# Where the products of 32 gates stand among attention and recurrence: half pieces at 64 places, or whole pieces at 32

## The chip, the cores and the metric

The kernel runs on one core of a Trainium2 chip. Five engines work from queues of their own and meet through semaphores: TensorE (PE in the profile, its weight loads PEld), VectorE (DVE), ScalarE (ACT), GpSimd (POOL) and SyncE (SP), which here does nothing but issue transfers. The metric is the time of one execution on the device in microseconds, the median of a few runs; lower is better.

## The reference

The model is a first block of two layers and then a second block of one. The change touches the first block, in both layers alike. A layer normalises the residual stream, projects it, mixes it in four branches (three attentions and a gated recurrence in two directions), weighs each branch by a gate, adds, projects, and runs a feed-forward part. Cut to what matters:

```python
for l in range(DEPTH):                                   # DEPTH = 2
    u = rms_norm(h, ln_mix[l])
    (aq, ak, av, bq, bk, bv, cq, ck, cv, dq, dzf, dzb, di, dg, gz) = split_in(u @ w_in[l])
    y_a = windowed_sink_attention(...)                   # branch a: keys within 128, a sink
    y_b = axial_rope_attention(...)                      # branch b: rotary, all keys
    y_c = differential_attention(...)                    # branch c: two softmaxes subtracted
    y_d = hgrn2_bidirectional(dq, dzf, dzb, di, dg, ...) # branch d: the recurrence
    gate = sigmoid(gz).reshape(Bn, L, N_BRANCH, D_MODEL)
    merged = sum(gate[:, :, n] * (y @ w_branch[l, n]) for n, y in enumerate((y_a, y_b, y_c, y_d)))
    h = h + merged @ w_out[l]
    ...                                                  # feed-forward
```

There are 528 tokens (16 learned ones and 512), the width is 1024, and `gz` has 4096 columns, so the gates are the largest projection of the mixing part: 32 pieces of 128 columns each.

## The kernel before

Products with fp32 weights are made from three products of halves: `multiply` (L397) issues hi x hi, lo x hi and hi x lo. A weight piece is loaded by SP into one of three raw slots, split into its high part by ACT (`split_scalar`, L482) and its low part by POOL (`split_pool`, L495); both run three pieces ahead of the use (`AHEAD = 3`).

**The gates' products.** They depend on `u` alone, so they may stand anywhere before the branches are merged. Twenty pieces stand among the attention's work, twelve among the recurrence's. A piece g is computed in two halves s of 264 tokens, each half 8 x 3 = 24 matmuls into a PSUM bank of its own, 6 or 7 (`gate_tensor`, L455). ACT copies each half from PSUM into one of two buffers (`gate_scalar`, L470); this marks the bank empty. After the second half ACT goes on, in the same queue, with the split of piece g + 3:

```python
    ac.activation(m["raw_gate"][:, g % 2, a:b], k.view(key, P, 0, b - a), ACT.Copy).then_inc(*k.read(key))
    if s:
        split_scalar(k, k.index[("gate", l, g), 0] + AHEAD)
```

The split waits for the load of that piece. SP's queue holds, for each piece in order: wait until ACT has copied both halves of piece g, store its buffer to HBM (`gate_store_sync`, L430), load piece g + 3 (`weights_sync`, L409). So ACT's split stands behind ACT's own eviction, SP's store and SP's load. POOL's list of splits is written out separately (`gates_pool`, L933) and does not depend on the places of the gates.

**The order.** Each engine walks the same list of turns and issues its own part of each turn, so the list fixes the order within every engine's queue, and semaphores do the rest. `attention_turns` (L999) makes the list of the attention: one stream for branch c, one for branches a, with the rotary preparation of b, and then b; `alternate` (L134) takes a unit from each in turn. A group of a branch passes through `scores` (PE; DVE or, for b, ACT takes them from PSUM), `softmax` (DVE finds the largest, ACT takes exponentials), `normalise` (DVE; for a ACT adds the sink's exponential) and `values` (PE transposes the weights, DVE and ACT copy them back, PE multiplies by the values). `rope` is the rotary turn: DVE squares and sums, ACT takes logarithm and exponential, DVE rotates, PE transposes. `turn_branch` transposes a finished branch. `recurrence_turns` (L1540) alternates fifteen `level` turns (DVE and ACT make factors for the next level, PE multiplies in 64-wide blocks, DVE copies the result by a mask) with eight `state` turns (PE transposes, ACT or DVE copies, PE multiplies, DVE updates a state). Turns such as `softmax`, `normalise` and `sub_norm` give PE nothing to do.

`with_gates` (L146) then puts the gates between the turns. Before the change it counts all turns, deals the halves out evenly over the list, and puts the eviction of a half (`gate_out`) right behind the product of the next half. So in the attention a half piece follows on every four or five turns, and in the recurrence one follows on each turn.

The rows of the trace name lines of helpers: L185 is any matmul, L188 any transpose on PE, L191 any ACT operation, L194, L197, L200, L206, L209, L212 and L215 operations of DVE or POOL, L221 any transfer. The tiles tell them apart: `psum<-uT_hi,weights_hi` and its two companions are a gate's product, `yT<-psum` with 264 columns is the eviction of a half, `weights_hi` is ACT's split, `weights_lo` POOL's, `score_ab` and `score_c` are scores, `probT_ab` and `probT_c` transposed weights of the attention, `metaT` the same for the 16 learned tokens.

Of the kernel before, what the change touches and what calls it, by code (L numbers as in the profile page):

```python
# [142 lines left out]
                yield unit  # L143


def with_gates(turns, first, last):  # L146


    halves = [(g, s) for g in range(first, last) for s in range(2)]
    out, n = [], 0  # L150
    for i, turn in enumerate(turns):
        out.append(turn)
        while n < len(halves) and (i + 1) * len(halves) >= (n + 1) * len(turns):
            out.append(("gate", *halves[n]))
            if n:
                out.append(("gate_out", *halves[n - 1]))
            n += 1
    return out + [("gate_out", *halves[-1])]


class Silent:
# [837 lines left out]
def attention_turns():  # L999


    def differential():
        yield from kind_units("c")
        yield [("sub_norm", "c"), ("turn_branch", "c")]

    def windowed_then_rotary():
        yield from alternate(kind_units("a"), ([("rope", i)] for i in range(NT)))
        yield [("turn_branch", "a")]
        yield from kind_units("b")
        yield [("turn_branch", "b")]  # L1010

    turns = [x for unit in alternate(differential(), windowed_then_rotary()) for x in unit]
    return with_gates(turns, 0, GATES_EARLY)
# [526 lines left out]
def recurrence_turns():  # L1540
    levels = ([("level", i)] for i in range(len(STEPS) + 1))
    states = ([("state", step)] for step in range(len(MARCH)))
    return with_gates([x for unit in alternate(levels, states) for x in unit], GATES_EARLY, GATES)
# [2379 lines left out]
```

How the kernel before makes its waits and increments, by code:

```python
    def wait_ge(self, semaphore, value):  # L178
        if self.engine is None or self.reached.get(semaphore.name, 0) >= value:
            return
        self.reached[semaphore.name] = value
        self.engine.wait_ge(semaphore, value)
# [226 lines left out]
def weights_sync(k):  # L409
    sp = k.sp
    stream = k.t["stream"]
    for i, (key, part, n, w, at) in enumerate(k.pieces):
        if i >= RAW_SLOTS and k.pieces[i - RAW_SLOTS][0][0] == "gate":
            gate_store_sync(k, *k.pieces[i - RAW_SLOTS][0][1:])
        if (key, part) in INVERSE_BEFORE:
            inverse_sync(k, k.second, INVERSE_BEFORE[(key, part)])
        if i >= RAW_SLOTS:
            old = i - RAW_SLOTS
            if not k.whole(old):
                sp.wait_ge(*k.at("weight_lo", old))
            elif k.issue:
                sp.wait_ge(*k.used(old))
        source = stream[at:at + P * n * w].rearrange("(p c) -> p c", p=P)
        sp.dma_start(k.raw(i), source).then_inc(*k.up(f"landed_{i % RAW_SLOTS}", i, step=16))
        if i >= 2 and k.pieces[i - 2][0][0] == "branch":
            gate_load_sync(k, *k.pieces[i - 2][0][1:])
# [2 lines left out]
def gate_store_sync(k, l, g):  # L430
    sp = k.sp
    sp.wait_ge(*k.emptied(("gate", l, g, 1)))
    sp.dma_start(k.t["scratch_gate"][g], k.mixers[l]["raw_gate"][:, g % 2, :]).then_inc(
        *k.up(f"gate_stored_{g % 2}", l, g, step=16))
# [2 lines left out]
def gate_load_sync(k, l, br, b):  # L437
# [1 line left out]
    for mark in k.ends(("recurrence", l)):  # L439
        sp.wait_ge(*mark)
    sp.wait_ge(*k.at(f"gate_stored_{g % 2}", l, g))
    if g >= GATES_IN:
```

## Time and profile before

| | us |
|---|---|
| median of 3 runs | 4933.22 (4921.31 to 4942.25) |
| the profiled execution's own time | 4926.24 |
| its span, first to last instruction | 4924.7 |
| attention, first layer | 477.74 |
| attention, second layer | 472.02 |
| recurrence, first layer | 145.28 |

The profile is of one execution. Times are in microseconds from the start of the span unless marked ns. An engine's busy time is the union of its instructions; matmuls are pipelined and their ends are modelled, so PE's busy time is an upper bound of its work. The granted clock (PEclk) is the mean share of full speed that the chip let PE have: it has two levels, 1.2 and 2.4 GHz, so 0.50 means 1.2 GHz throughout and 1.00 means 2.4 GHz throughout. A bracket at the end of a timeline row gives the idle time of the engine just before it and what ended that.

### The profile page before, as it was taken

The numbers are of one execution on the slowest core, as the hardware profiler recorded it, in microseconds if no ns is written. First come the engines' busy times: TensorE is split into PE (matmuls) and PEld (weight loads), VectorE is DVE, ScalarE is ACT, GpSimd is POOL, SyncE is SP. The second block draws the span as 40 slices with busy tenths as digits, with TensorE's granted clock in tenths as the row PEclk, the third lists the DMA queues.
The fourth block names the chain that finished last, engine by engine and source line by source line (L and its number), as shares of the span: only waits on it lengthen the run. The fifth ranks groups of instructions, "written<-read, shape, count | busy, mean of one in ns | idle before, by whom it ended". The sixth has DMA issues, their size and how long they took to land. (4 is left out here: it accounts for less than half of the span.)

```text
span 4924.7 us, 54244 instructions
## 1 busy us (share of the span) xinstructions
PE 4092.6 (83%) x22548; PEld 3313.0 (67%) x22548; DVE 1434.2 (29%) x2514; ACT 1387.9 (28%) x2351; POOL 1289.4 (26%) x1172
## 2 busy tenths in 40 slices
PE   5699879769997689879779998558989979796998
PEld 4477668759976467668759974136777665575776
DVE  1333235420000343235420000233334332123641
ACT  2223232332212223332333210222343331223222
POOL 3111021244533111021245531002212310333553
PEclk9777788889998778789889999768988979998999
DMA  5011011232323011111232324400100001231332
GB/s 173 21 37 40 26 59 53 86 110 82 91 77 99 21 39 40 33 59 52 80 116 74 91 77 146 143 30 20 32 18 18 20 18 48 73 98 52 90 91 77
DMA packets 141905, 321.23 MB, mean 65 GB/s; under 512 B 47897, under 2 KB 59545, under 8 KB 141401
## 3 DMA queue, kind: packets, MB, share of 16 engines
q1 hardware_dynamic: 122160, 279.24, 18.8%
q10 hardware_dynamic: 19500, 38.52, 2.3%
q8 instruction: 179, 2.93, 0.2%
q14 instruction: 66, 0.54, 0.0%
HBM read 288.10 MB, written 33.92 MB: 65 GB/s over the span
## 5 line engine op out<-in xcount | busy, mean ns | idle before, releaser
L194 POOL TENSOR_TENSOR weights_lo<-weights,weights_hi 128x1024 fp32r<-128x1024 f32 (+1 forms) x422 | 906.0, 2148 | 2395.6 <-ACT weights_hi L191 2395.6
L185 PE MATMUL psum<-uT_hi,weights_hi 128*128 128x264 f32 x2816 | 881.9, 313 | 48.1 <-issue 20.1
L185 PE MATMUL psum<-uT_hi,weights_lo 128*128 128x264 f32 x2816 | 861.4, 306 | 0.0
L185 PE MATMUL psum<-uT_lo,weights_hi 128*128 128x264 f32 x2816 | 856.8, 304 | 0.0
L191 ACT ACTIVATE weights_hi<-weights 128x1024 fp32r<-128x1024 f32 (+1 forms) x422 | 404.9, 960 | 1115.9 <-PE psum L185 812.3
L185 PEld LDWEIGHTS psum<-uT_hi,weights_hi 128*128 128x128 f32 x2816 | 594.9, 211 | 90.8 <-issue 60.6
L185 PEld LDWEIGHTS psum<-uT_hi,weights_lo 128*128 128x128 f32 x2816 | 595.7, 212 | 0.0
L185 PEld LDWEIGHTS psum<-uT_lo,weights_hi 128*128 128x128 f32 x2816 | 593.0, 211 | 0.0
L185 PE MATMUL psum<-hT,weights 128*128 128x512 f32 (+1 forms) x736 | 268.6, 524 | 7.0 <-DVE hT L194 5.9
L185 PE MATMUL psum<-weights_hi,middle_hi 128*16 128x512 f32 (+1 forms) x616 | 244.9, 398 | 11.3 <-POOL middle_lo L194 11.3
L185 PE MATMUL psum<-weights_hi,middle_lo 128*16 128x512 f32 (+1 forms) x616 | 244.6, 397 | 0.0
L185 PE MATMUL psum<-weights_lo,middle_hi 128*16 128x512 f32 (+1 forms) x616 | 244.1, 396 | 0.0
L185 PEld LDWEIGHTS psum<-hT,weights 128*128 128x128 f32 x736 | 141.3, 195 | 125.4 <-issue 117.9
L185 PE MATMUL psum<-weights_hi,uT_hi 128*128 128x512 f32 (+3 forms) x400 | 151.7, 379 | 66.8 <-POOL uT_lo L194 35.5
L191 ACT ACT_TABLE_LOAD x120 | 154.0, 1283 | 105.0 <-PE psum L185 60.8
L194 DVE TENSOR_TENSOR middle_work<-middle_work,psum 128x528 f32<-128x528 f32 x44 | 31.0, 704 | 494.2 <-PE psum L185 494.2
L185 PE MATMUL psum<-qkT 32*128 32x512 f32 (+6 forms) x480 | 151.9, 449 | 6.4 <-ACT tok L191 2.0
L185 PE MATMUL psum<-u2T_hi,weights_hi 128*128 128x512 f32 x352 | 140.6, 400 | 14.9 <-POOL weights_lo L194 7.7
L194 DVE TENSOR_TENSOR h<-h,psum 128x512 f32<-128x512 f32 (+1 forms) x40 | 27.4, 686 | 427.7 <-PE psum L185 427.7
L185 PE MATMUL psum<-weights_hi,uT_lo 128*128 128x512 f32 (+3 forms) x400 | 151.9, 380 | 0.0
L185 PE MATMUL psum<-weights_lo,uT_hi 128*128 128x512 f32 (+3 forms) x400 | 150.7, 377 | 0.0
L185 PEld LDWEIGHTS psum<-weights_hi,middle_hi 128*16 128x16 f32 (+1 forms) x616 | 108.4, 176 | 48.1 <-POOL middle_lo L194 12.2
(420 smaller groups left out, 6977.7 us busy)
## 6 DMA issues: line engine op xcount, KB each, us to landing
weights<-in_stream SPq DMA_DIRECT2D x443, 512.0 KB, 3.7
scratch_gate<-yT SPq DMA_DIRECT2D x64, 264.0 KB, 2.1
gate<-scratch_gate SPq DMA_DIRECT2D x64, 264.0 KB, 3.5
scratch_h<-h ACTq DMA_DIRECT2D x16, 512.0 KB, 5.0
weights<-in_stream SPq DMA_DIRECT2D x64, 128.0 KB, 3.0
h<-scratch_h ACTq DMA_DIRECT2D x12, 512.0 KB, 5.4
scratch<-scratch_row ACTq DMA_DIRECT2D x8, 528.0 KB, 11.5
bias_c<-scratch ACTq DMA_DIRECT2D x8, 464.0 KB, 5.0
```

Source lines behind the costliest of these rows:

```text
L185: return self.engine.matmul(*a, **k) if self.engine else SILENT
L191: return self.engine.activation(*a, **k) if self.engine else SILENT
L194: return self.engine.tensor_tensor(*a, **k) if self.engine else SILENT
```

## The change

`with_gates` counts only turns that give PE work (`ON_TENSOR`). A piece's two halves are put together at one place, at odd multiples of the spacing; its two evictions (and with them the split, the store and the load behind them) are put together at the even multiples, halfway to the next piece. In the attention the whole pieces thus stand every nine or ten of PE's turns, with the evictions four or five turns behind them. In the recurrence the order becomes level, whole piece, state, two evictions, level, and from level 9 on, where there are no states left, two levels stand between pieces. Nothing else is changed, and all the rest of the turns keep their order.

```diff
--- before.py
+++ after.py
@@ -143,19 +143,24 @@
                 yield unit
 
 
+ON_TENSOR = {"scores", "values", "rope", "turn_branch", "level", "state"}
+
+
 def with_gates(turns, first, last):
 
 
-    halves = [(g, s) for g in range(first, last) for s in range(2)]
-    out, n = [], 0
-    for i, turn in enumerate(turns):
+    count = sum(turn[0] in ON_TENSOR for turn in turns)
+    marks = []
+    for n, g in enumerate(range(first, last)):
+        marks.append((2 * n + 1, [("gate", g, s) for s in range(2)]))
+        marks.append((2 * n + 2, [("gate_out", g, s) for s in range(2)]))
+    out, done = [], 0
+    for turn in turns:
         out.append(turn)
-        while n < len(halves) and (i + 1) * len(halves) >= (n + 1) * len(turns):
-            out.append(("gate", *halves[n]))
-            if n:
-                out.append(("gate_out", *halves[n - 1]))
-            n += 1
-    return out + [("gate_out", *halves[-1])]
+        done += turn[0] in ON_TENSOR
+        while marks and done * 2 * (last - first) >= marks[0][0] * count:
+            out += marks.pop(0)[1]
+    return out + [x for _, unit in marks for x in unit]
 
 
 class Silent:
```

Two stretches of the list as they come out, in the attention (`scores b,2,3` is the fourth score of group 2 of branch b) and in the recurrence:

```
before: values c,5,0 | values a,3,1 | values c,5,1 | values a,3,2 | gate 10,0 | gate_out 9,1 | softmax c,6 | scores c,7,0 | values a,3,3 |
        scores c,7,1 | gate 10,1 | gate_out 10,0 | softmax a,4 | normalise a,4 | values a,4,0 | scores c,7,2 | values a,4,1 | gate 11,0 | gate_out 10,1
after:  values c,5,0 | values a,3,1 | gate 10,0 | gate 10,1 | values c,5,1 | values a,3,2 | softmax c,6 | scores c,7,0 | values a,3,3 |
        gate_out 10,0 | gate_out 10,1 | scores c,7,1 | softmax a,4 | normalise a,4 | values a,4,0 | scores c,7,2 | values a,4,1 | gate 11,0 | gate 11,1
before: level 1 | gate 21,0 | gate_out 20,1 | state 1 | gate 21,1 | gate_out 21,0 | level 2 | gate 22,0 | gate_out 21,1 | state 2
after:  level 1 | gate 21,0 | gate 21,1 | state 1 | gate_out 21,0 | gate_out 21,1 | level 2 | gate 22,0 | gate 22,1 | state 2
```

## Rows read from the trace of the kernel before

**Rows 1.** The page, its first part: busy time of each engine, share, instructions.

```profile
PE 4092.6 (83%) x22548; PEld 3313.0 (67%) x22548; DVE 1434.2 (29%) x2514; ACT 1387.9 (28%) x2351; POOL 1289.4 (26%) x1172
```

**Rows 2.** Busy time by stretch: length, then PE, PEld, DVE, ACT, POOL, PEclk, DMA.

```profile
162.36:640.10 477.74, 398.81 (x2082) 315.89 (x2081) 168.62 (x319) 136.47 (x324) 44.82 (x19) 0.74 0.10 32
757.42:902.70 145.28, 140.51 (x1137) 134.39 (x1136) 83.86 (x217) 36.57 (x62) 22.74 (x11) 0.91 0.18 56
1653.10:2125.12 472.02, 393.66 (x2081) 311.49 (x2081) 168.72 (x319) 136.59 (x324) 44.85 (x19) 0.75 0.10 33
```

**Rows 3.** The same view of the first layer's forty half pieces in attention.

```profile
260.96:264.14 3.18, 3.18 (x26) 3.04 (x25) 2.21 (x4) 0.76 (x3) 0.00 (x0) 1.00 0.02 5
...
302.22:307.87 5.65, 5.65 (x26) 5.41 (x25) 3.51 (x5) 2.94 (x8) 2.37 (x1) 0.50 0.00 0
...
496.80:501.07 4.27, 4.27 (x27) 4.23 (x27) 2.12 (x4) 0.00 (x0) 0.00 (x0) 0.71 0.00 0
508.07:513.41 5.34, 5.34 (x25) 5.12 (x24) 2.84 (x3) 2.32 (x7) 0.00 (x0) 0.55 0.00 0
...
sum 176.64, PE 176.64 PEld 171.15 DVE 48.45 ACT 46.26 POOL 16.11; mean PE 4.42 PEld 4.28 DVE 1.21 ACT 1.16 POOL 0.40
```

**Rows 4.** The same view, sum of the second layer's forty.

```profile
sum 173.32, PE 173.31 PEld 168.13 DVE 49.92 ACT 46.35 POOL 16.15; mean PE 4.33 PEld 4.20 DVE 1.25 ACT 1.16 POOL 0.40
```

**Rows 5.** Timeline, eight matmuls of the values at either clock: start, us, engine.

```profile
315.63 1.97 PE L185 MATMUL psum<-tok,probT_c 128*128 128x64 f32 x8
...
325.48 1.10 PE L185 MATMUL psum<-tok,probT_c 128*128 128x64 f32 x8
```

**Rows 6.** Waits of the first attention: in total, times, longest us.

```profile
ACT weights_hi L191 <- DMA weights<-in_stream: 82.3, 19, 5.6
```

**Rows 7.** Timeline, an eviction and what follows.

```profile
333.71 0.37 ACT L191 ACTIVATE yT<-psum 128x264 f32<-128x264 f32 x1
...
338.12 1.06 ACT L191 ACTIVATE weights_hi<-weights 128x1024 fp32r<-128x1024 f32 x1 [4.04 <-DMA weights<-in_stream]
...
339.25 2.34 POOL L194 TENSOR_TENSOR weights_lo<-weights,weights_hi 128x1024 fp32r<-128x1024 f32 x1 [33.57 <-ACT weights_hi L191]
339.30 2.31 DVE L194 TENSOR_TENSOR stat_ab<-stat_ab 128x4 f32<-128x4 f32 x1 [3.09 <-ACT stat_ab L191]
...
342.43 0.66 PE L185 MATMUL psum<-tok,metaT_ab 16*128 16x64 f32 x2 [5.82 <-DVE probT_ab L206]
```

**Rows 8.** Groups of PE in the first attention: busy, mean ns, idle before.

```profile
L188 PE MATMUL psum<-ident,score_c 128*128 128x128 f32 (+3 forms) x100 | 16.7, 331 | 13.7 <-DVE score_c L200 13.7
...
L188 PE MATMUL psum<-ident,tok 128*128 128x128 f32 x12 | 3.5, 432 | 26.7 <-DVE tok L194 26.7
```

**Rows 9.** Timeline, waits of PE in the first attention.

```profile
225.45 0.90 PE L188 MATMUL psum<-ident,tok 128*128 128x128 f32 x3 [6.39 <-DVE tok L194]
...
415.42 1.04 PE L188 MATMUL psum<-ident,score_ab 128*16 128x128 f32 x8 [1.47 <-ACT score_ab L191]
...
517.13 2.30 PE L188 MATMUL psum<-ident,score_c 128*16 128x128 f32 x10 [3.72 <-DVE score_c L200]
...
575.01 1.09 PE L188 MATMUL psum<-ident,score_ab 128*128 128x128 f32 x4 [4.82 <-ACT score_ab L191]
```

**Rows 10.** Timeline, PE and DVE in the first recurrence.

```profile
774.78 0.68 PE L185 MATMUL psum<-recurrent,tail_turned 128*128 128x128 f32 x4 [0.61 <-DVE tail_turned L206]
...
872.69 2.46 DVE L194 TENSOR_TENSOR level_eq<-rec_q,level_eq 128x640 f32<-128x640 f32 x1 [0.89 <-ACT level_eq L191]
...
879.01 0.83 DVE L194 TENSOR_TENSOR level_eq<-rec_q,level_eq 128x640 f32<-128x640 f32 x1
...
885.33 3.62 PE L185 MATMUL psum<-level_eq,level_k 64*128 64x64 f32 x32
...
889.78 1.49 DVE L194 TENSOR_TENSOR level_k<-rec_k,rec_k 128x1280 f32<-128x1280 f32 x1
```

**Rows 11.** Busy time of a half piece in the recurrence, as rows 3.

```profile
781.97:786.68 4.71, 4.71 (x27) 4.69 (x26) 1.31 (x5) 1.06 (x1) 1.99 (x1) 0.64 0.17 67
```

## The prediction, made before the change was run

> **What bounds the kernel now.** I read the page's shares first, then the busy time by stretch, then in the two stretches that the change touches the rows of the gates' products, the waits, and the timeline.
>
> TensorE (PE) is busy 83% of the whole span, twice what any other engine but its own weight loads shows [rows 1]. The change reorders work in four stretches alone: attention and recurrence of the first layer, 477.74 and 145.28 us, and of the second, 472.02 and a recurrence like the first's [rows 2]. In attention PE is busy 398.81 of 477.74 us, so it waits 79 us, at a mean granted clock of 0.74: 48% of the stretch, or 229 us, at 2.4 GHz, the rest at 1.2. In the recurrence it is busy 140.51 of 145.28 us at 0.91. So a layer is PE's queue, run in its written order; what the change can move is the clock under that queue and the waits between its pieces.
>
> The products first. A half piece is 24 matmuls of 264 columns. It takes 3.18 us where the clock is 1.00 throughout and 5.65 us where it is 0.50 throughout; most are mixed, as 4.27 us at 0.71 [rows 3]. Twelve of the first layer's forty rows stand at 1.00, five at 0.50, and 23 see the clock rise inside. The forty sum to 176.64 us (mean 4.42), in the second layer to 173.32 [rows 3, 4]. Weighing each of the forty by its clock, 65 us of them ran at 2.4 GHz; 229 - 65 = 164 us at 2.4 lie in the other work, about 4.1 us for each half piece and 5.9 for each of the 28 that began below full clock.
>
> **The change, part by part.** No instruction, byte or wait is added or dropped. POOL's list and the order of SP's queue are untouched; DVE's list is the same. PE gets 20 + 12 whole pieces of 48 matmuls a layer instead of 40 + 24 halves, and ACT's two evictions of a piece, which were at two neighbouring places, stand together, halfway to the next piece.
>
> *Products.* A mixed half of length d and clock c spent 2(1-c)d at 1.2 GHz before the rise: 2.5 us for the row at 0.71; the rows at 0.50 had no rise in 5.65 us. Middle: 4.1 us. A whole piece does 4.1 / 0.235 = 17 matmuls slowly (5.65 / 24 = 0.235 us each) and 31 at 3.18 / 24 = 0.1325: 8.2 us. If 17 of 20 start cold, twenty take 17 x 8.2 + 3 x 6.4 = 159 us: 14 to 18 less than now, I take **-14** a layer. Ends: rise after 2.5 us, 149 us (-26); after 6 us, 180 us (+5).
>
> *Other work in attention.* Each rise also gives fast time to the attention work behind it, and there will be 17 to 20 rises instead of 28. Same fast time: 0. At 5.9 us for each of 20 pieces, 118 instead of 164. I take the middle, 141: 23 us less, of which PE is busy three quarters (17 us); eight matmuls of the values take 1.10 us fast and 1.97 slow, 1.8 times [rows 5], so those 17 us cost 0.8 x 17 = **+14**; at 118 us it is +27.
>
> *The moved stores.* This is the change's hidden wait. Behind ACT's second eviction stands, in the same queue, the split of the weights three pieces on, and those land only after SP has seen the eviction, issued the store and then the load: in attention ACT stands 82.3 us in 19 such waits [rows 6], 4.04 us in the one shown. Two evictions, wait and split hold ACT 0.37 + 0.37 + 4.04 + 1.06 = 5.8 us; POOL's half of the split (2.34 us) then also slows a small DVE operation to 2.31 us, and PE waited 5.82 us for the chain [rows 7]. Now the hold begins where PE starts a half piece (4.4 us of cover); four of PE's waits, some 16 us, still come from it. After the change it begins midway between pieces, where PE's next turns want ACT: exponentials, the copies of transposed probabilities, the rotary logarithms.
>
> I walked PE's new order from piece to piece with the durations above. PE's waits now are mostly transposes of the tokens after the rotary turns (26.7 us), and of the scores (13.7 for branch `c` alone) [rows 8]. **Longer, from the hold:** the third rotary turn, whose exponentials and logarithm now stand behind it, 4.9, and the fourth 1.2; pieces 3 and 4, values that want ACT's copy, 2.5 each; 6, the same, 3.4; 9, like the 5.82 us row, 3.5; 10, exponentials of `a`'s last group, 4.3; 12, score copies for a bank, 2.4; 15, the norm of branch `c`, 3.0; five others together 2.2. Sum 29.9. **Longer, from a product no longer in between:** the last group of `c` waits 3.72 us after a half piece of 5.34, and would wait 9.0 (+5.3); `a`'s last group waits 1.47 after one of 3.18 (+3.2); values of `c` behind piece 6, +1.8 [rows 3, 9]. Sum 10.3. **Shorter, since a whole piece now stands in the chain:** the last rotary turn, 6.39; values of `b`, two such rows as 4.82, 9.5 together; the 5.82 us; small ones 4.7. Sum 26.4. Net **+14**; ends -20 (the hold costs nothing new at any place, with a little more of the rest covered) and +34 (little of the shorter list comes true).
>
> *Recurrence.* A level is 3.62 us of PE, a state 1.4 us with a wait of 0.61 for its copy [rows 10]. Now half pieces stand between level and state; afterwards state and level, and from level 9 on two levels, are adjacent. The clock falls now after a level in four of the first eight, and the half piece behind it takes 4.71 us at 0.64 [rows 11]; with 5 us of such small matmuls in a row I expect it in six or seven: 2.5 more falls x 1.5 us (4.71 against 3.18) = 4, and 2 more in the pairs of levels. DVE does, after a state, its updates (1.3 us), two differences and two products of 0.83 each, and copies (2.7). The products wait for ACT's exponentials, which now stand behind the hold, and collide with POOL's split (2.46 us instead of 0.83 [rows 10]); DVE ends about 12 us after the state, PE wants it after 3.6 + 6.4 + 0.4 = 10.4: 1.6 us late in each second state, less where the clock fell: 3. The last level needs DVE's sum of keys, finished at 891.27 us, 2.3 after the level before it, and the half piece that hid this is gone: 2.3. Sum **+11**; ends +4 (falls and lateness nearly as now) and +17.
>
> *Sum.* Per layer -14 + 14 + 14 + 11 = +25; two layers +50. The profiled run took 4926.24 us (span 4924.7 and 1.5 around it): 4976. The median of the runs is 4933.22, 7 us higher, within their own spread; between 4976 and 4983 I put **4980**.
>
> **A rule against it.** The rows show that the clock rises inside a half piece or just behind it and is mostly lost before the next [rows 3]. The Trainium skill, TensorE: Matmul & The Clock Gate, section "HAM oscillation — how this bites in real kernels", says that work cut into short bursts pays the return to full clock at every burst and should be run in fewer, longer ones. By that rule this change helps; what it would give here is the second rival. The trace agrees for the products; that the work behind them loses by it is my reading.
>
> **The rivals.**
>
> 1. *The hold stays covered.* If ACT reaches the moved evictions early, or PE late, the 29.9 us fall away and the 5 us of the recurrence that hang on ACT and DVE: 25 - 35 = -10 a layer, 4906 us: not slower. It decides once PE's waits in attention come to less than 79 - 11 = 68 us. For it: most holds now cost PE nothing. Against: those sit beside half a piece. Chance 0.20, half of it just inside the 0.5%.
> 2. *The clock pays.* Pieces rise early (-26), the work behind keeps its 164 us (0), the recurrence has no more falls (+5), waits +14: -7 a layer, 4912. It shows as a granted clock in attention of 0.78 or more. Against: half as many places from which a rise can spread. Chance 0.17, mostly inside the 0.5%.
> 3. *Every hold is paid.* All 20 at 5.8 us are 116, 16 of them paid already: 100 where I count 30, so +95 a layer, 5116. Against: at pieces 2, 5, 7, 8, 16, 17 I find nothing waiting. Chance 0.06.
> 4. *It does not do what it says*, and PE's order hardly moves the time: 4926. PE runs its queue in order, so only if all the terms cancel. Chance 0.02.
>
> **How the numbers follow.** My forecast has 0.55. A measurement of this kernel tells about 0.5%, 25 us, from no change: faster means below 4908, slower above 4958. Of the forecast 0.53 lies above, 0.02 within; rival 3 adds 0.06: slower 0.59. Rivals 1 and 2 give 0.14 below and most of the rest within: same 0.27. For the range, the four ends taken together half as far as they reach (they are unlikely to fall all on one side) give about -33 and +29 a layer around +25: 4910 to 5034, rounded to **4908 to 5030**, which takes in most of rivals 1 and 2 and leaves rival 3 out.
>
> **What would show it.** Right: whole pieces of about 8 us; attention stretches of about 491 us with 90 us or more of waits, PE waiting for ACT or DVE within 6 us of an eviction's end, at pieces 0, 4, 6, 9, 10 and 15; no wait before the last rotary turn and before `b`'s third and fourth group; granted clock near 0.74; recurrence of 156 us with a wait before the last level. Wrong: attention under 470 us, a clock over 0.78, or waits under 68 us.

## The result and the profile after

The changed kernel takes 5010.38 us (median; 4997.75 to 5024.24) beside 4927.27 us of the kernel before in the same comparison (4916.76 to 4942.25): a ratio of 1.0167, 95% interval 1.0123 to 1.0211. It is slower, as forecast, by 83 us where I had forecast some 50; 5010 lies inside the range, in its upper part. The profiled execution took 5001.52 us with a span of 5000.0, 75.3 more than the one before.

PE is busy 30 us longer although it does the same instructions; the other 45 us are new waits. The page of after, its first part, as [rows 1]:

```profile
PE 4122.5 (82%) x22548; PEld 3324.8 (66%) x22548; DVE 1455.1 (29%) x2514; ACT 1384.9 (28%) x2351; POOL 1289.9 (26%) x1172
```

To compare stretch with stretch I take bounds that hold the same instructions in both kernels. Attention goes from the rotary turn of the learned tokens to the first product of the recurrence's projections; it is some 12 us longer than in [rows 2], 2 at the start and 10 at the end, where the kernel before has a half piece and a wait. The recurrence goes from the first level to the end of the last one. Busy time by stretch, columns as in [rows 2], first of before, layer by layer, then of after:

```profile
160.12:650.12 490.00, 405.33 (x2110) 320.50 (x2110) 169.25 (x321) 138.54 (x327) 44.96 (x20) 0.74 0.11 35
750.65:896.66 146.01, 141.24 (x1129) 135.02 (x1129) 86.96 (x224) 37.39 (x63) 22.00 (x10) 0.89 0.18 56
1650.89:2135.24 484.35, 400.07 (x2110) 315.99 (x2110) 169.35 (x321) 138.66 (x327) 44.98 (x20) 0.75 0.11 35
2235.51:2381.47 145.96, 141.19 (x1129) 134.97 (x1129) 86.98 (x224) 37.31 (x63) 22.04 (x10) 0.89 0.17 56
```

```profile
157.38:670.97 513.59, 411.75 (x2110) 315.88 (x2110) 171.21 (x321) 138.92 (x327) 45.51 (x20) 0.69 0.10 33
770.37:929.96 159.59, 152.11 (x1129) 145.88 (x1129) 97.51 (x225) 36.35 (x63) 22.90 (x11) 0.81 0.16 51
1687.10:2200.47 513.37, 409.83 (x2109) 313.68 (x2110) 171.46 (x321) 139.09 (x327) 45.23 (x20) 0.70 0.11 33
2299.64:2459.13 159.49, 152.04 (x1129) 145.98 (x1129) 97.57 (x225) 36.33 (x63) 22.91 (x11) 0.81 0.16 51
```

The four stretches are 23.6, 13.6, 29.0 and 13.5 us longer, 79.7 together; everything else gives 4.4 back. The granted clock fell in all four. The same view of the whole pieces in attention (two of the first layer's, its sum, and the second layer's sum), which answers to [rows 3, 4]:

```profile
157.81:166.43 8.62, 8.62 (x50) 8.48 (x50) 0.21 (x1) 0.00 (x0) 0.00 (x0) 0.67 0.01 2
...
601.06:607.19 6.13, 6.13 (x51) 5.99 (x50) 1.23 (x3) 5.38 (x12) 2.40 (x1) 1.00 0.03 11
...
sum 156.56, PE 156.56 PEld 154.38 DVE 23.62 ACT 29.68 POOL 13.72; mean PE 7.83 PEld 7.72 DVE 1.18 ACT 1.48 POOL 0.69
...
sum 154.76, PE 154.76 PEld 152.59 DVE 21.79 ACT 28.40 POOL 12.69; mean PE 7.74 PEld 7.63 DVE 1.09 ACT 1.42 POOL 0.63
```

So one attention splits into three terms: the products (these sums), PE's other work (its busy time less the products) and PE's waits (the stretch less the busy time).

| us, one attention | first layer, before | after | difference | second layer | forecast |
|---|---|---|---|---|---|
| products | 176.6 | 156.6 | -20.1 | -18.6 | -14 |
| other work | 228.7 | 255.2 | +26.5 | +28.3 | +14 |
| waits of PE | 84.7 | 101.8 | +17.2 | +19.3 | +14 |
| sum | 490.0 | 513.6 | +23.6 | +29.0 | +14 |

The clock accounts for all of the second term. By the records of the granted clock in the two traces, PE did 130.3 us of the first layer's other work at 2.4 GHz and 98.4 us at 1.2 GHz before, 98.2 and 156.9 us after. With 1.97 us of slow time for 1.10 of fast [rows 5], that is 185 us of work at 2.4 GHz before and 186 after: the same work, more of it at the slow clock.

### The profile page after: what moved, and what is told of

Its sections match the earlier page's. It is cut to its first block and busy times, and to the rows that moved or that the text cites. A ratio compares the mean times of both kernels' runs of the same rounds, so it can differ in the third digit from the quotient of the medians.

```text
span 5000.0 us, 54244 instructions
## 1 busy us (share of the span) xinstructions
PE 4122.5 (82%) x22548; PEld 3324.8 (66%) x22548; DVE 1455.1 (29%) x2514; ACT 1384.9 (28%) x2351; POOL 1289.9 (26%) x1172
## 5 line engine op out<-in xcount | busy, mean ns | idle before, releaser
L190 PE MATMUL psum<-uT_hi,weights_hi 128*128 128x264 f32 x2816 | 865.1, 307 | 48.1 <-POOL weights_lo L199 18.1
L190 PE MATMUL psum<-uT_hi,weights_lo 128*128 128x264 f32 x2816 | 850.7, 302 | 0.0
L190 PE MATMUL psum<-uT_lo,weights_hi 128*128 128x264 f32 x2816 | 846.0, 300 | 0.0
L190 PEld LDWEIGHTS psum<-uT_hi,weights_hi 128*128 128x128 f32 x2816 | 583.8, 207 | 69.4 <-issue 39.8
L190 PEld LDWEIGHTS psum<-uT_hi,weights_lo 128*128 128x128 f32 x2816 | 584.4, 208 | 0.0
L190 PEld LDWEIGHTS psum<-uT_lo,weights_hi 128*128 128x128 f32 x2816 | 581.8, 207 | 0.0
L190 PE MATMUL psum<-qkT 32*128 32x512 f32 (+6 forms) x480 | 176.2, 509 | 6.4 <-ACT tok L196 2.0
```

The costliest lines, as they stand in the source:

```text
L190: return self.engine.matmul(*a, **k) if self.engine else SILENT
```

## The experiments

Theory: whole pieces leave fewer places at which the clock can rise, so that the attention's other work runs slower (**places**), and beside that the moved evictions make ACT stand still where PE wants it (**hold**). The rival: the other work is slow because of the new waits, which break the clock (**waits**); then both terms have one cause. The table gives the first layer's attention for every run, by the same three terms; the second layer's other work is within 6 us of it in every run. The clock is the mean granted clock of the stretch, and rises are the times that it goes from 1.2 to 2.4 GHz there, counted in the trace. Worked out as above, the other work comes to 182 to 187 us at 2.4 GHz in every row, so its differences are the clock's throughout. The expectations were written with wider bounds: 232 and 257 us of other work in them answer to 229 and 255 here, and the 576.8 us in e1 and the 446 in e9 take in the projections behind the attention.

| kernel | ratio to before (95%) | products | other work | waits | clock | rises |
|---|---|---|---|---|---|---|
| before | 1 | 176.6 | 228.7 | 84.7 | 0.74 | 29 |
| after | 1.0167 (1.0123 to 1.0211) | 156.6 | 255.2 | 101.8 | 0.69 | 18 |
| e1, second store at the next piece | 1.0103 (1.0081 to 1.0126) | 156.9 | 261.0 | 87.6 | 0.70 | 19 |
| e2, split apart | 1.0067 (1.0042 to 1.0093) | 154.6 | 254.9 | 81.5 | 0.70 | 18 |
| e3, halves, stores halfway | 1.0084 (1.0062 to 1.0107) | 168.4 | 220.8 | 101.8 | 0.76 | 27 |
| e4, quarters (79 of 80 inside) | 0.9969 (0.9948 to 0.9991) | 178.4 | 228.0 | 75.8 | 0.77 | 22 |
| e5, halves, split apart | 0.9866 (0.9845 to 0.9887) | 170.4 | 213.6 | 73.8 | 0.79 | 26 |
| e6, a half again halfway | 1.0426 (1.0400 to 1.0451) | 234.2 | 228.9 | 117.1 | 0.75 | 29 |
| e7, as e3, split apart | 1.0020 (1.0006 to 1.0035) | 178.1 | 226.6 | 83.9 | 0.74 | 28 |
| e8, whole, places exchanged | 1.0327 (1.0310 to 1.0344) | 160.1 | 279.6 | 110.9 | 0.65 | 20 |
| e9, halves shifted (39 of 40) | 0.9947 (0.9931 to 0.9964) | 171.7 | 222.4 | 81.6 | 0.75 | 28 |
| e10, e9 and e5 (39 of 40) | 0.9823 (0.9789 to 0.9857) | 168.2 | 215.4 | 69.3 | 0.77 | 24 |

**e1: whole pieces, the second store begun at the next piece.**

```diff
-        marks.append((2 * n + 1, [("gate", g, s) for s in range(2)]))
-        marks.append((2 * n + 2, [("gate_out", g, s) for s in range(2)]))
+        behind = [("gate_out", g - 1, 1)] if n else []
+        marks.append((2 * n + 1, [("gate", g, 0)] + behind + [("gate", g, 1)]))
+        marks.append((2 * n + 2, [("gate_out", g, 0)]))
+    marks.append((2 * n + 2, [("gate_out", g, 1)]))
```

> Whole pieces at the places of the change, the first eviction still halfway; the second eviction, and with it the split, the store and the load behind it, is moved to the next piece, behind its first half on ACT's list, so that the hold of ACT begins where PE starts half a piece, as in the kernel before. My theory (places): the attention's other work is slow because only 20 places can raise the clock, and the hold costs waits beside that. Then PE's waits in an attention fall by about 25 us and the other work stays near 257 us with about 20 rises: attention from rotary turn to the recurrence's projections near 552 us (576.8 now), the whole about 4955 us. Rival (waits): the clock falls because of the waits; then the other work returns to about 232 us with them, and the whole to about 4910 us. Rival (no hold): the moved hold costs nothing; 5010 us.

It took 4979.21 us. Attention and the sum of its products:

```profile
157.17:662.62 505.45, 417.86 (x2110) 317.94 (x2110) 161.54 (x321) 139.80 (x327) 45.10 (x20) 0.70 0.10 33
...
sum 156.89, PE 156.88 PEld 153.98 DVE 15.58 ACT 35.57 POOL 28.52; mean PE 7.13 PEld 7.00 DVE 0.71 ACT 1.62 POOL 1.30
```

The waits fell to 87.6 us, 14 less (I had expected 25), and the other work did not follow them: 261.0. That is the theory's kind of outcome, with less of the hold gone than I had thought (4979 us lies midway between my 4955 and the 5010 of a hold that costs nothing), and it speaks against the rival.

**e2: the split apart.** ACT's split leaves `gate_scalar` and stands behind the next whole piece as a turn of its own; evictions, stores and loads stay where the change puts them.

```diff
-    if s:
-        split_scalar(k, k.index[("gate", l, g), 0] + AHEAD)
...
-        marks.append((2 * n + 1, [("gate", g, s) for s in range(2)]))
+        marks.append((2 * n + 1, [("gate", g, s) for s in range(2)] + [("gate_split", g - 1)] * (n > 0)))
...
```

> As the changed kernel, but ACT's split of the weights three pieces on no longer stands right behind the second eviction: it stands behind the next whole piece on ACT's list, when the load has landed. Evictions, stores and loads stay halfway. Theory of places: the 80 us of ACT standing still for the weights in an attention are gone, PE's waits fall by about 25 to 30 us a layer, the other work stays near 257 us: about 4950 us. Rival of waits: other work returns to about 232 us too: about 4905 us. If the longer waits come only from the products that no longer stand between (the 10.3 us of the prediction and more), 5000 us or above.

It took 4962.43 us. Attention, the sum of its products, the recurrence, and ACT's waits for the weights in the attention (total, times, longest):

```profile
157.89:648.82 490.93, 409.48 (x2109) 313.23 (x2110) 164.80 (x321) 139.13 (x327) 45.07 (x20) 0.70 0.11 35
...
sum 154.59, PE 154.59 PEld 152.21 DVE 19.82 ACT 31.15 POOL 23.09; mean PE 7.73 PEld 7.61 DVE 0.99 ACT 1.56 POOL 1.15
...
749.13:910.19 161.06, 153.76 (x1129) 147.79 (x1129) 84.52 (x225) 38.06 (x63) 23.25 (x11) 0.80 0.16 50
...
ACT weights_hi L196 <- DMA weights<-in_stream: 16.9, 5, 4.8
```

In the changed kernel the same wait is 85.2 us in 20 times. With the hold gone PE waits 81.5 us, below the 84.7 of the kernel before, and the other work stands at 254.9, as in the changed kernel (255.2), with the same 18 rises. **The slow other work does not come from the waits.** It also prices the hold: 20.4 us in this layer, 22 in the other. The recurrence is no shorter for it, 161.06 us against 159.59: its loss is not the hold. With the hold gone the first attention takes 490.9 us, 1 more than before the change, so there the faster products and the slower other work nearly cancel; most of the 33 us by which this run is still longer than the kernel before lies in the two recurrences, 15 in each.

**e3: half pieces as before, evictions halfway.**

```diff
+    for n, half in enumerate(halves):
+        marks.append((2 * n + 2, ("gate", *half)))
+        marks.append((2 * n + 3, ("gate_out", *half)))
...
```

> Half pieces at the 64 places of the kernel before; only the evictions, with split, store and load, are moved to halfway between two half pieces. Theory of places: PE's waits rise, as the hold now begins without a product beside it, by about 15 to 25 us in an attention, while the number of rises (about 30) and the other work (232 us) stay as before: about 4965 us. Rival of waits: with the waits the clock falls too, the other work goes to 250 us or more: about 5000 us. If the hold is covered at any place: 4927 us.

It took 4969.94 us. Attention, its products, the recurrence:

```profile
160.39:651.42 491.03, 389.19 (x2110) 306.68 (x2110) 171.61 (x321) 138.82 (x327) 44.94 (x20) 0.76 0.11 35
...
sum 168.36, PE 168.36 PEld 163.12 DVE 49.04 ACT 34.63 POOL 15.09; mean PE 4.21 PEld 4.08 DVE 1.23 ACT 0.87 POOL 0.38
...
751.25:916.59 165.34, 151.34 (x1129) 144.79 (x1129) 89.33 (x224) 37.19 (x63) 22.05 (x10) 0.83 0.15 49
```

This is e2 turned round: the waits of the changed kernel (101.8) with the many places of the kernel before, and the other work is fast, 220.8. The two runs separate the terms from both sides. The hold costs 17 us in an attention here as well; that attention is nevertheless only 1 us longer than before, because products and other work ran 16 us faster, which I had not expected, and the recurrence lost 19.

**e4: quarters.** `gate_tensor` issues 12 matmuls at a place instead of 24, at twice as many places.

> The kernel before with every half piece dealt out in two quarters of 12 matmuls, at 80 places in an attention and 48 in a recurrence; evictions behind the next half as before. Theory of places: more places spread the fast clock further, other work falls below 220 us in an attention, the whole to about 4885 us, as long as a quarter can raise the clock. If a quarter is too short for that, the rises fall below 25 in an attention, the products of an attention go to 200 us or more, and the whole to 4980 us or above. Rival of waits: about 4927 us.

It took 4916.45 us. Attention and its products:

```profile
156.46:638.53 482.07, 406.31 (x2097) 310.33 (x2098) 166.22 (x321) 138.75 (x327) 44.88 (x20) 0.77 0.11 35
...
sum 178.35, PE 178.34 PEld 165.26 DVE 69.23 ACT 36.88 POOL 10.14; mean PE 2.26 PEld 2.09 DVE 0.88 ACT 0.47 POOL 0.13
```

The theory's gain did not come. Twice the places gave 22 rises instead of 29, as I had expected of quarters that mostly fail to raise the clock (six of the 22 fall inside a quarter, the rest behind one), but the products were not slow for it (178.4), since a fast stretch lasted longer (11.6 us on average, 8.2 before), and the other work stayed at 228.0; the waits fell by 9 us. So more places give nothing by themselves, and the number of rises does not order the runs either (e10 has 24 and faster other work than the kernel before with 29). My theory is narrowed to this: what counts is the time at 2.4 GHz that the products leave to the other work, the rises times their length, and twenty places gave less of it. The rival named the time best, 4927 us, though not its reason: other work did not follow the waits here either.

**e5: half pieces as before, the split apart**, one half piece behind the eviction (`gate_split` of piece g - 1 at the second half of piece g).

> The kernel before with one thing changed: ACT's split of the weights three pieces on stands one half piece later on ACT's list than the eviction whose store and load it waits for, so that ACT no longer stands still for the load (82 us in 19 waits in an attention before). Theory of the hold: the four of PE's waits that came from it (some 16 us) and the 5.75 us at the end of an attention go, clock and places as before: 15 to 20 us a layer less, about 4893 us. Rival: behind the hold the next chain is as late, or the clock gives it back; 4915 us or more.

It took 4859.7 us, faster than both kernels. Attention, its products, ACT's waits for the weights:

```profile
158.47:616.24 457.77, 383.93 (x2109) 303.15 (x2110) 168.01 (x321) 138.24 (x327) 45.34 (x20) 0.79 0.12 37
...
sum 170.35, PE 170.35 PEld 165.08 DVE 49.74 ACT 48.45 POOL 25.80; mean PE 4.26 PEld 4.13 DVE 1.24 ACT 1.21 POOL 0.65
...
ACT weights_hi L193 <- DMA weights<-in_stream: 13.2, 5, 4.1
```

The 86 us that ACT stood still are 13, and PE's waits are 10.9 us fewer (I had expected 15 to 20: the wait at the end of an attention remains). The larger part of the gain I had not expected: other work -15, products -6. The rises are 26 against 29, so the fast stretches lasted longer (10.1 us on average against 8.2). Waits and clock are thus not wholly apart: removed waits can lengthen a fast stretch, though in e2 they did not.

**e6: the second half computed once more, halfway.** The changed kernel with 24 matmuls repeated at 20 more places of each attention; nothing else moves but the evictions behind them.

```diff
-        marks.append((2 * n + 2, [("gate_out", g, s) for s in range(2)]))
+        again = [] if first else [("gate_again", g, 1)]
+        marks.append((2 * n + 2, again + [("gate_out", g, s) for s in range(2)]))
...
```

> The changed kernel, but in the attention each piece's second half is computed once more halfway to the next piece (24 extra matmuls at 20 more places an attention, 40 an execution; work added on purpose), and evicted behind that. It tells whether a place with products makes the other work faster. Theory of places that raise the clock: rises in an attention go from 20 to 35 or more, the other work from 257 to 235 us or less, though the products grow by 70 to 85 us. Rival (the other work is slow for another reason, the waits or their order): other work stays at 250 us or more. The whole about 5100 us by the first, 5150 by the second.

It took 5134.76 us. Attention and its products, the repeated ones among them:

```profile
156.69:736.88 580.19, 463.12 (x2590) 379.64 (x2590) 169.03 (x321) 139.77 (x327) 45.76 (x20) 0.75 0.09 29
...
sum 234.23, PE 234.23 PEld 229.45 DVE 41.38 ACT 49.23 POOL 20.32; mean PE 5.86 PEld 5.74 DVE 1.03 ACT 1.23 POOL 0.51
```

The other work is 463.1 - 234.2 = 228.9 us, what it was before the change (228.7), with 29 rises (before: 29; I had expected 35). Work that is good for nothing but the clock brings back the whole 26 us that the change had taken from the other work, while PE waits longer than ever (117 us). That it is the whole 26 to within 0.2 us is luck: in the second layer 228.1 us stand beside 226.8 before, and a shift of the halves alone moves this term by 6 (e9). The time lay nearer the rival's 5150 us than my 5100, as PE's waits grew by 15 us an attention, which I had left out. As a gain it is none, since it costs 78 us of products. As a cause it is shown: more places with products make the other work faster, against longer waits.

**e7: e3 with the split apart.**

> Half pieces at the 64 places with evictions halfway, as in the third run, and ACT's split moved behind the next half piece. Theory of the hold: the waits that the third run showed more than the kernel before (17 us in an attention, 9 in a recurrence) go, and the other work keeps its 224 us: about 4905 us. Rival (the evictions themselves, not the hold behind them, are late halfway): 4950 us or more.

It took 4939.83 us. The waits went as expected, from 101.8 to 83.9 in the attention and in the recurrence too (147.5 us long now), but the other work did not keep its 220.8: 226.6, and the products went from 168.4 to 178.1. The time is between my 4905 us and the rival's 4950. I take the speed that e3 had shown for luck of where its rises fell; that is a reading, as no run tests it.

**e8: whole pieces at the even multiples, evictions at the odd ones.**

> As the changed kernel, with the two kinds of places exchanged: whole pieces at the even multiples of the spacing, evictions at the odd ones, so that every piece stands among other turns than in the run of the change. It tells the number of places from the luck of where they fall. Theory of places: 19 to 21 rises in an attention and 250 us or more of other work again, whatever the turns; the whole 5000 us within 25. Rival (the other work was slow because of the particular turns): other work 240 us or less, the whole below 4970 us.

It took 5081.9 us, above the range that I gave. Attention and products:

```profile
159.39:709.98 550.59, 439.66 (x2110) 340.83 (x2110) 170.95 (x321) 139.38 (x327) 44.83 (x20) 0.65 0.10 31
...
sum 160.07, PE 160.07 PEld 157.72 DVE 21.73 ACT 24.83 POOL 6.17; mean PE 8.00 PEld 7.89 DVE 1.09 ACT 1.24 POOL 0.31
```

Among other turns the few places cost even more: other work 279.6 us with 20 rises, shorter ones (8.4 us on average, 11.0 in the changed kernel). So the direction belongs to the few places (a loss of 26 and of 51 us in two placings, while no run with more places lost over 7 in either layer), the size to the placing.

**e9: half pieces shifted by half a spacing.**

> The kernel before with its half pieces shifted by half a spacing, evictions behind the next half as before. It tells how much of products and other work hangs on the luck of the places with their number unchanged. Theory of places: 27 to 32 rises in an attention, products and other work together within 12 us of the 446 of the kernel before, waits within 10 us: 4927 us within 30. Rival: a shift alone moves the other work by the 25 us that the change did; 4950 us or more, or 4900 or less.

It took 4896.77 us. Other work 222.4, waits 81.6, and products 171.7 for 39 halves, 4.40 each as before (4.42): a shift with the number of places unchanged moves other work by 6 us, a quarter of what the change did, and the whole by 0.5%. By the whole time my theory just missed: 4897 us is the lower end of its 4927 within 30, and the rival had named 4900 or less. The attention's terms are as the theory said (28 rises, products and other work 7 us less with one half piece fewer, waits 3 less).

**e10: e9 with the split apart.**

> Both edits that helped half pieces: shifted by half a spacing, and ACT's split one half piece behind the eviction. If the two gains add (waits 10 us a layer from the split, products and other work 12 us from the shift and 20 from the split), 4830 us. If the gain in the clock is luck of the places each time, it does not add: only the waits add for sure, 4876 us, and anything between 4830 and 4900 may come out.

It took 4850.53 us, the fastest of all: 1.8% below the kernel before. Waits 69.3 and other work 215.4. The gains added in part: less than the 4830 of full addition, better than the waits alone.

## Why the prediction was right, step by step

**The bound.** PE's queue in its written order, as read: the four stretches that [rows 2] name took 79.7 us more, all the rest 4.4 us less.

**Products: -14 forecast, -20 and -19 measured.** Whole pieces were put at 8.2 us if they start cold, 17 of 20, and 6.4 if not; the 18 that began below full clock took 8.0 on average, the other two 6.13. The step stands, a little small.

**Other work: +14 forecast, +26.5 and +28.3 measured; this is the mis-sized term.** The prediction had the right row and left it: 5.9 us of fast time behind each of 20 pieces make 118 us, and it took the middle between that and 164. Measured: at a clock of 0.69, 0.38 of 513.59 us, or 195, ran at 2.4 GHz; the twenty rows weighed by their clocks hold 79.5 of them; 116 are left for the rest. The low end was the answer, and with it the prediction's own working gives +27. That the working comes out so well is partly luck. In the bounds used here the rest had 174 us before and has 119 after by the clock's records, so 55 were lost and not 46; but PE was busy in 32 of them and not in three quarters (130 us before, 98 after), and 0.8 times 32 is 26. Nor is the rate a law: in e8, with the same number of pieces, PE was busy in 65 us of fast time. The sign that the prediction had named for its own size, a granted clock near 0.74, failed with this term: 0.69 and 0.70. With that term the sum would have been about 38 a layer instead of 25, near the 37.2 (23.6 + 13.6) and 42.5 (29.0 + 13.5) measured. e2, e3 and e6 show the mechanism, not only the size.

**Waits: +14 forecast, +17.2 and +19.3 measured**, by luck, as two errors cancelled. The hold was put at 29.9 and cost 20 to 22 (e2 against after); what the products between had covered was put at -16 net and gave -3 (e2 against before: 81.5 and 84.7). Place by place much came as walked. Timeline of PE in after: the third, fourth and last rotary turn (the learned tokens have the first), then `a`'s last group, `c`'s last group and the norm of branch `c`:

```profile
192.29 0.87 PE L193 MATMUL psum<-ident,tok 128*128 128x128 f32 x3 [11.41 <-DVE tok L199]
...
213.08 0.87 PE L193 MATMUL psum<-ident,tok 128*128 128x128 f32 x3 [9.36 <-DVE tok L199]
...
228.69 0.49 PE L193 MATMUL psum<-ident,tok 128*128 128x128 f32 x3
...
431.94 1.45 PE L193 MATMUL psum<-ident,score_ab 128*16 128x128 f32 x6 [9.35 <-ACT score_ab L196]
...
555.42 1.88 PE L193 MATMUL psum<-ident,score_c 128*16 128x128 f32 x8 [8.98 <-DVE score_c L205]
...
576.12 1.23 PE L193 MATMUL psum<-ident,y_c 16*128 16x16 f32 x5 [9.23 <-DVE y_c L205]
```

The same waits in e2, where the hold is gone (third and fourth rotary turn, `a`'s and `c`'s last group, the norm):

```profile
190.42 0.87 PE L193 MATMUL psum<-ident,tok 128*128 128x128 f32 x3 [8.90 <-DVE tok L199]
...
208.23 0.87 PE L193 MATMUL psum<-ident,tok 128*128 128x128 f32 x3 [6.70 <-DVE tok L199]
...
417.79 1.45 PE L193 MATMUL psum<-ident,score_ab 128*16 128x128 f32 x6 [4.54 <-ACT score_ab L196]
...
539.59 1.66 PE L193 MATMUL psum<-ident,score_c 128*16 128x128 f32 x7 [8.98 <-DVE score_c L205]
...
557.94 1.44 PE L193 MATMUL psum<-ident,y_c 16*128 16x16 f32 x6 [6.89 <-DVE y_c L205]
```

`c`'s last group was forecast at 9.0 and waits 8.98 with or without the hold: a product no longer in between, as said. `a`'s last group waited 1.47 [rows 9]; 4.54 without the hold (+3.1, forecast +3.2) and 9.35 with it (+4.8, forecast +4.3). The norm lost 2.3 to the hold (forecast 3.0). The third rotary turn lost 2.5 to it (forecast 4.9), and the fourth 2.7 (forecast 1.2). The last one has no wait, and no wait of over 0.6 us stands before `b`'s third and fourth group. Of the hold's list pieces 3 and 4 were wrong: the waits near them (2.16 and 3.60) are the same in e2 (2.25 and 3.61). The wait of 3.6 us there for branch `c`'s scores was on none of my lists.

**Recurrence: +11 forecast, +13.6 and +13.5 measured.** The wait before the last level is 2.38 us (forecast 2.3). No second state waits for DVE, so those 3 us were wrong. The clock took their place: 10.9 us more busy time where I had 6. I had looked for it mostly in the pieces, as half pieces that start cold; but the eleven pieces in the stretch take 80.2 us and the same work took 80.6 before, so nothing was lost or gained on the products, and levels and states take it all (60.6 us before, 72.0 after, at 2.4 GHz for 52.6 and 42.8 of them). Over half of it stands at the end, where two levels are adjacent. Timeline of PE, the last six levels of after (two of them in the third row, the last one multiplying `rec_q`):

```profile
884.98 3.39 PE L190 MATMUL psum<-level_eq,level_k 64*128 64x64 f32 x32
888.69 4.69 PE L190 MATMUL psum<-level_eq,level_k 64*128 64x64 f32 x32 [0.32 <-DVE level_k L199]
901.17 8.90 PE L190 MATMUL psum<-level_eq,level_k 64*128 64x64 f32 x64
918.03 3.44 PE L190 MATMUL psum<-level_eq,level_k 64*128 64x64 f32 x32
923.85 6.11 PE L190 MATMUL psum<-rec_q,level_k 64*16 64x128 f32 x40 [2.38 <-DVE level_k L199]
```

And two of the same levels of before, which stand alone between half pieces (a third is in [rows 10]):

```profile
866.03 3.39 PE L185 MATMUL psum<-level_eq,level_k 64*128 64x64 f32 x32
...
893.29 3.37 PE L185 MATMUL psum<-rec_q,level_k 64*16 64x128 f32 x40
```

The six cost 26.5 us in after and 20.8 in before, where each takes 3.37 to 3.66. That the adjacency itself does it is read from these rows and not shown; no run moved the levels alone. e2 excludes the wait for the load: ACT stands 4.3 us for the weights there instead of 42.9, and the recurrence is no shorter.

**The rivals.** PE's waits rose, so the hold did not stay covered (rival 1 asked for less than 68 us). The clock went to 0.69 and not to 0.78 or more, so rival 2 is out: by the Trainium skill (TensorE: Matmul & The Clock Gate, "HAM oscillation — how this bites in real kernels") longer bursts should pay, and for the bursts themselves they did, 20 us; but the small matmuls that ran on behind a burst lost 26, which the rule leaves out of the account. Rival 3 would have shown 100 us of hold instead of 20.

**Still open.** How many rises a given order will have, and how long each lasts. e4, e5, e7, e8 and e9 each missed or surprised by 6 to 25 us a layer on that term alone. The count of places told whole pieces alone (255 to 280 us of other work in the first layer) from all the rest (214 to 229), and nothing finer.

## What to carry to other kernels

In this kernel PE's clock rises almost only in dense products or right behind them: 28 of the 29 rises of before fall inside a half piece or within 0.4 us of its end, and all 18 of after inside a piece. Such products pay for more than themselves: before dense work is gathered into fewer and longer pieces, count the time at full clock that the light work between them has now and would lose. The rate measured before was a better guess at that here than a middle between it and no loss. A wait for a load that stands in an engine's queue right behind the eviction which starts that load stalls the whole queue, and moving it one step later was worth more here than any placing of the products: 0.6 to 1.3% in four pairs of runs (e2 against after, e5 against before, e7 against e3, e10 against e9), where the best placing gained 0.5 (e9). A change of order that moves little but where the clock rises shifted this kernel by half a per cent with half pieces (e9) and by 1.6 with whole ones, part of it in waits (e8 against after), so a gain of that size in one placing proves little about the next.

## What the hardware showed that I had not expected

The clock falls under work, not only under waits. Busy time by stretch, in the first layer's attention, between two whole pieces of after (the piece, what follows it, the stretch before the next, the next):

```profile
283.17:290.69 7.52, 7.52 (x51) 7.38 (x50) 0.00 (x0) 0.00 (x0) 0.00 (x0) 0.79 0.01 2
290.69:294.04 3.35, 3.33 (x22) 2.42 (x22) 1.19 (x6) 0.46 (x2) 0.00 (x0) 1.00 0.00 0
294.70:305.19 10.49, 10.49 (x28) 5.46 (x28) 3.87 (x5) 4.00 (x11) 0.00 (x0) 0.59 0.24 76
305.19:313.57 8.38, 8.38 (x50) 8.24 (x49) 0.69 (x1) 0.86 (x2) 2.37 (x1) 0.70 0.00 0
```

PE is shown busy for all 10.49 us of the third row, with a gap of 0.66 us just before, and the granted clock is 0.59 there: it fell to 1.2 GHz 1.9 us into the row. The piece behind it starts slow again. (The ends of matmuls are modelled, so PE may stand still a little where it is shown busy.) Nor had I thought that extra products would bring back the other work's whole 26 us (e6) while PE's waits are the longest of all runs.
